# Prompt attention: query tiles walked from both ends alternately

**Profiler page.** One profiled execution on the slowest core, in us unless ns is written; L12 is line 12 of the kernel. 1 busy time (PEld: TensorE's weight loads), 2 busy tenths in 40 slices (PEclk: granted clock), 3 DMA queues, 4 the chain that ended last, 5 costly groups with the idle time before them and its releaser, 6 DMA issues. The chain is left out here.

```text
span 3660.3 us, 63882 instructions
## 1 busy us (share of the span) xinstructions
PE 3387.4 (93%) x26683; PEld 2926.8 (80%) x26683; DVE 1500.9 (41%) x2722; ACT 864.9 (24%) x1625; POOL 642.4 (18%) x433
## 2 busy tenths in 40 slices
PE   8898897898778869999999998999998999999999
PEld 5666666554446649999999997888878999999999
DVE  4465666422466663322222323534424332322322
ACT  2233222111356622211111112423323211111110
POOL 0000000203000004222212223221113322222221
PEclk9899999899799979999999999999999999999999
DMA  2000000303200041211111112111113111111111
GB/s 104 16 24 10 26 8 14 128 27 82 81 1 1 1 161 47 70 63 52 45 40 40 52 35 96 41 54 66 38 69 123 50 54 36 50 35 43 49 40 66
DMA packets 77729, 186.30 MB, mean 51 GB/s; under 512 B 28412, under 2 KB 42556, under 8 KB 75468
## 3 DMA queue, kind: packets, MB, share of 16 engines
q1 hardware_dynamic: 60892, 141.85, 11.2%
q0 software_dynamic: 12272, 40.38, 3.5%
q10 hardware_dynamic: 4352, 1.05, 0.1%
HBM read 159.45 MB, written 27.92 MB: 51 GB/s over the span
## 5 line engine op out<-in xcount | busy, mean ns | idle before, releaser
L190 PE MATMUL ps<-ff_x,ff_wh 128*128 128x384 f32 (+1 forms) x3960 | 775.3, 329 | 0.0
L190 PEld LDWEIGHTS ps<-ff_x,ff_wh 128*128 128x128 f32 x3960 | 669.0, 188 | 0.8
L190 PE MATMUL ps<-ff_x,ff_wl 128*128 128x384 f32 (+1 forms) x2112 | 465.9, 329 | 0.0
L190 PEld LDWEIGHTS ps<-ff_x,ff_wl 128*128 128x128 f32 x2112 | 361.0, 188 | 0.0
L552 DVE TENSOR_TENSOR resid<-resid,ps 128x384 f32 (+1 forms) x240 | 113.4, 528 | 390.3 <-PE ps L190 390.3
L190 PE MATMUL ps<-ff_hh,ff_dh 128*128 128x384 f32 (+1 forms) x1056 | 234.0, 330 | 9.3 <-DVE ff_hl L544 4.6
L190 PE MATMUL ps<-ff_hh,ff_dl 128*128 128x384 f32 (+1 forms) x1056 | 233.7, 329 | 0.0
L190 PE MATMUL ps<-ff_hl,ff_dh 128*128 128x384 f32 (+1 forms) x1056 | 233.4, 329 | 0.0
L539 DVE TENSOR_TENSOR ff_prod<-ff_silu,ps 128x384 f32<-128x384 f32 x132 | 62.3, 527 | 349.5 <-PE ps L190 349.5
L273 POOL TENSOR_TENSOR ff_wl<-ff_w,ff_wh 128x1024 fp32r<-128x1024 f32 x44 | 111.9, 2543 | 500.4 <-ACT ff_wh L415 500.4
L190 PEld LDWEIGHTS ps<-ff_hh,ff_dh 128*128 128x128 f32 x1056 | 180.6, 188 | 11.0 <-DVE ff_hl L544 5.8
(11 more groups left out here) (601 smaller groups left out, 6152.6 us busy)
## 6 DMA issues: line engine op xcount, KB each, us to landing
ff_w<-in_wg SPq DMA_DIRECT2D x44, 512.0 KB, 3.2
ff_w<-in_wu SPq DMA_DIRECT2D x44, 512.0 KB, 3.2
ff_wd<-in_wd POOLq DMA_DIRECT2D x48, 256.0 KB, 3.1
ff_wd<-in_wd POOLq DMA_DIRECT2D x32, 320.0 KB, 3.4
rw_w<-in_w_rwkv SPq DMA_DIRECT2D x14, 512.0 KB, 3.3
ns_past<-in_cache_slc SPq DMA_DIRECT2D x48, 128.0 KB, 2.2
np_w<-in_w_nsa SPq DMA_DIRECT2D x8, 652.0 KB, 7.8
resid<-in_x SPq DMA_DIRECT2D x1, 4352.0 KB, 14.7
```

The lines of the kernel that those rows point to most:

```text
L190: mm = pe.matmul(g.ps[:, bank + c, 0:n], w[:, k, :], x[:, o:o + n], start=(first and i == 0), stop=(last and i == 2))
```

**Old kernel.**

| | before |
|---|---|
| median of 3 runs | 3665.02 us (3663.47 to 3665.56) |
| the profiled execution's own time | 3661.75 us |
| its span in the profile | 3660.3 us |
| TensorE (PE) busy in the span | 3387.4 us, 93% |
| VectorE (DVE), ScalarE (ACT) busy in the span | 1500.9 us, 864.9 us |
| the stage, about 952 to 1285 us: PE, DVE, ACT busy | 267.22, 209.86, 187.56 us of 333 us |

**Computes.**

```python
NSA_HEADS, NSA_KV, HEAD_DIM, WINDOW, Q_BLOCK = 8, 2, 64, 512, 128
# for each block of 128 queries:
o_cmp = softmax(q @ kc, where cmp_end <= tq) @ vc                    # 63 compressed keys
o_slc = softmax(q @ k_sel, where k_pos <= tq) @ v_sel                # selected blocks: 16 of 16, so all keys so far
o_win = softmax(q @ k_win, where tq - WINDOW < wp <= tq) @ v_win     # sliding window
o = g[..., 0:1] * o_cmp + g[..., 1:2] * o_slc + g[..., 2:3] * o_win
```

**Change tried.** The list of pairs is built anew: two head groups (t, r) of tile 7, then alternately one of the tiles 7, 6, 5, 4 and one of the tiles 0, 1, 2, 3, and two head groups of tile 3 at the end; each head group keeps its two parts in a row. Long tiles (4 to 7) sum into bank 6 and short ones into bank 7, and the waits and the places of `store` follow the new order.

```diff
-    pairs = [(t, r, part) for t in range(8) for r in range(4) for part in range(2)]
+    long, short = [(t, r) for t in (7, 6, 5, 4) for r in range(4)], [(t, r) for t in (0, 1, 2, 3) for r in range(4)]
+    units = long[0:2] + [u for two in zip(long[2:], short) for u in two] + short[14:16]
+    pairs = [(t, r, part) for t, r in units for part in range(2)]
+    last_of = {t: pairs.index((t, 3, 1)) for t in range(8)}
+    finished = sorted(range(8), key=lambda t: last_of[t])
+    bank_of = lambda t: 6 if t >= 4 else 7
+    ahead = {6: 7, 5: 6, 4: 5, 1: 0, 2: 1, 3: 2}
...
-                if r == 0 and part == 0 and t >= 2:
-                    pe.wait_ge(stored, t - 1)
+                if r == 0 and part == 0 and t in ahead:
+                    pe.wait_ge(stored, finished.index(ahead[t]) + 1)
...
-                        mm = pe.matmul(g.ps[64 * gr:64 * gr + 64, 6 + t % 2, r * P:r * P + P], v, probT[part][:, gr * n + s, :],
+                        mm = pe.matmul(g.ps[64 * gr:64 * gr + 64, bank_of(t), r * P:r * P + P], v, probT[part][:, gr * n + s, :],
...
-                dve.wait_ge(summed, 8 * t + 8)
+                dve.wait_ge(summed, last_of[t] + 1)
...
-                if y % 8 == 1 and y > 8:
-                    store(y // 8 - 1)
+                for t in finished:
+                    if last_of[t] == y - 2:
+                        store(t)
...
-            store(7)
+            for t in finished:
+                if last_of[t] >= len(pairs) - 2:
+                    store(t)
```

More of the change, by code:

```diff
@@ L1162, in store @@
             def store(t):
-                dve.wait_ge(summed, 8 * t + 8)
+                dve.wait_ge(summed, last_of[t] + 1)
                 for gr in range(2):
                     for par in range(2):
-                        of = g.ps[64 * gr:64 * gr + 64, 6 + t % 2, :].rearrange("p (c r b) -> p c r b", r=2, b=P)[:, :, par, :]
+                        of = g.ps[64 * gr:64 * gr + 64, bank_of(t), :].rearrange("p (c r b) -> p c r b", r=2, b=P)[:, :, par, :]
                         m = dve.tensor_copy(g.act[64 * par:64 * par + 64, 2 * gr:2 * gr + 2, t * P:t * P + P], of)
```

**Predicted.** The prediction took each step to be bound by its chain through one score buffer, not TensorE's total work. Joints of about 7 us plus clock 3 us net, less about 1 us of drain, gave 9 us slower: 3674 us, range 3660 to 3687.

**After the run.** The kernel needs nearly the same time, 0.26% more.

The changed kernel takes 3674.68 us (median of 14 runs, 3665.55 to 3680.13), the kernel before 3665.07 us beside it; the ratio is 1.0026 with a 95% interval of 1.0018 to 1.0033, about 9.6 us slower. The profiled execution took 3670.45 us.

A forecast was written before the change was run, and what follows sets the result against it.

The forecast's parts named there:

- No step is bound by TensorE before: Whole stage: each step lasts as long as its chain of scores, maximum, exponential, move and second exponential; no gain from mixing.
- A short head group's first step becomes 4.1 us: Short step after a long pair: hiding that pair's transposes and value sums makes about 4.1 us of TensorE work.
- The joints: Short first steps behind long pairs: 1.1 us net for each of four tile 0 groups, 0.6 for tile 1; about 7 us.
- The return of 0.5 us: Long step behind a tile 0 group: it loses one move from its chain, 0.5 us back.
- 0.6 us net: Joint loss counted for tile 1, beside almost nothing for tiles 2 and 3.
- 2.6 us by the estimate: Tile 0's first step at full clock, by estimate, where it took 3.43 us at half clock.
- The clock costs 3 us net: Stage start: short tiles lose some 5 us now; two long head groups there, bound by TensorE, lose 5 to 15 us.
- A shorter drain returns 1 us: Stage end: the drain behind a short last pair is shorter, returning about 1 us.
- the strongest way to not slower: Dense long groups raise the clock within some 10 us, 5 us come back, ending at 3662 us; chance within 0.2% 0.30.

**Why the prediction came out at the right time, on partly wrong terms.**

The words first. A head group is worked through as two pairs, part 0 and then part 1; tiles 4 to 7 are long, tiles 0 to 3 short. A step is the time from the scores of one pair to those of the next, so a head group has a first and a second step.

The forecast was 3674 us (3660 to 3687), about 9 us slower; measured were 3674.7 us and 9.6 us slower. **The main cause is the clock of TensorE inside the alternation, which the prediction did not have.** Where a long head group follows a short one, TensorE has only the short pairs' small transposes and sums to hide under the long chain of maximum and exponentials, and sits idle for 1.5 to 3.0 us behind tiles 0 to 2. Behind most of the longer gaps its granted clock fell to 0.50 (1.2 of 2.4 GHz), and the next step took 6.8 to 7.6 us in place of 6.03: seven such steps, 9.3 us in the trace. With matmuls of no use laid into the gaps and nothing else changed, those steps came back to 6.03 us, the stage from 346.5 us (344.4 in a second trace) to 337.2 us, and the kernel to 3666.5 us (0.9999 of before, 0.9986 to 1.0012), where the changed kernel beside it took 3673.9 us.

Point by point:

- *No step is bound by TensorE before, each by its chain, so nothing is to be gained from mixing.* Right in direction: in the changed kernel, too, the scores behind every long step were released by an exponential. Three long steps, the first ones of the second head groups of tiles 4 to 6, became 1.05 to 1.16 us shorter, as VectorE's copying out of a finished tile (1.72 us) moved from them to the first head groups of these tiles; the drain aside, no other long step became more than 0.5 us shorter.
- *A short head group's first step becomes 4.1 us, bound by TensorE.* Right: 3.97 to 4.19 us for tile 0, with no idle time ahead of the next scores.
- *The joints, the places where a short head group follows a long one and carries its transposes and sums, cost 7 us net.* Too much. With the gaps filled, leaving out half of the long pairs' part 0 sums shortened the short first steps by 4.9 us, so the joints have a price. Against before, where tile 0 ran at half clock, those steps grew by only 3.7 us in sum, and long first steps behind the first two head groups fell by 3.2 us (78.29 to 75.07): 0.5 us net. The return of 0.5 us for a long step behind a tile 0 group was right (6.34 to 5.89, 5.78 to 5.30), but steps behind tile 1 returned 0.2 us too. For tile 1 the trace before has first steps at full clock without a joint, 3.48 and 3.55 us; in the changed kernel those two took 3.78 us, 0.2 to 0.3 us more, where 0.6 us net were counted. What a first step of tile 0 takes at full clock without a joint, 2.6 us by the estimate, no run showed.
- *The clock costs 3 us net, all of it at the start, where two long head groups become bound by TensorE.* This is the step that failed. The start came out about even: the two long head groups there took 29.3 us where 25.2 us were needed before (4.1 us), and part 1 of tiles 0 to 2, now at full clock, returned 5.2 us. Nor were those long groups bound by TensorE: it sat idle for 4.99 us ahead of their second scores, and an exponential released each set behind the first. The fall inside the stage was left out, since the middle of the stage before stood at 1.00. The sign was there: the argument that long steps are bound by their chain means that TensorE idles as soon as there is less to hide, and the trace of before shows half clock where the pairs are short (0.50 from 952 to 975 us).
- *A shorter drain returns 1 us.* About, but nothing of it was left: the last step was 8.9 us longer than an undisturbed step of its kind before (14.95 against 6.03) and 7.3 us in the changed kernel (12.78 against 5.45), which returns 1.6 us, and a half-clock step of tile 3 took 1.5 us back.

So the right time was luck, from two errors that cancel: 9.3 us missed in the middle, and 10 us forecast for joints and start that were nearly nothing net. What the forecast named as the strongest way to not slower, short tiles at full clock with 5 us back beside smaller joint losses, did come about, and the kernel was slower all the same. A descending order without alternation, which has the long start but no gaps of that kind, took 3667.3 us (1.0010, 1.0001 to 1.0019), and that too says that the alternation is the larger part.

What stays open: 30 more such matmuls behind the very first scores, added to those in the gaps, gave 3660.3 us (0.9982, 0.9971 to 0.9994), but the traced stage was no shorter. The stage began between 946.8 and 955.4 us in the traces, behind code that no kernel here changed, so one trace does not settle differences of a few microseconds over the whole span.

**What to carry to other kernels.**

When a reorder leaves the work alone, look not only for the steps that become bound by another engine, but for the steps in which TensorE now has too little to do: an idle stretch costs nothing itself where the chain is elsewhere, and still costs the step behind it if the clock falls (6.03 us became 7.51 here). Mixing long and short work can be expected to pay where one of them is bound by the engine that the other leaves free; that is an argument which no run here tested, and here both hang on the same kind of chain. When gaps are filled to hold a clock, size the filling from a measured one. A first filling was sized at 61 ns a matmul and each took 114: the steps behind the gaps won 9.4 us in the trace, the overrun steps gave back 7.6, and the kernel took 3679.7 us, no less than without filling.

**What the runs showed of the hardware.**

In the alternation the granted clock fell to half behind idle stretches of TensorE of 2.0 to 3.0 us, and not behind each: of ten gaps of 1.76 to 3.00 us seven were followed by a fall in one execution of the changed kernel and six in the other; where extra matmuls had cut them to 0.24 to 1.32 us, none was. The length of one gap does not decide it: the same gap of 3.00 us was followed by a fall in one of the two executions and not in the other, and in the kernel before, one of 2.13 us was followed by scores at full clock, and one of 1.38 us by scores at half (1.57 us for what took 0.92 beside it). The Trainium skill's page "TensorE: Matmul & The Clock Gate", Part 1, says that "the default state is throttled, and activity releases the throttle", and that the count of slow matmuls at a kernel's start varies from run to run. The traces agree with the first by the half-clock short tiles (0.57 from 1250 to 1300 us) at the end of the descending order. They show such a spread at the stage's start, where the first step of the changed kernel took 7.20 us at a mean clock of 0.87 in one execution and 9.10 us at 0.50 in the other, and in the falls, seven and six at partly different steps.

A fall was short, and the idle time of its step did not absorb it: at a mean clock of 0.77 TensorE's busy time in a step rose from 4.70 to 6.22 us, and the step from 6.03 to 7.51. The scores, which the chain of maximum and exponentials waits for, took 2.23 us there in place of 1.35. Matmuls whose results nothing reads held the clock too: with the gaps filled it was 1.00 in all windows from 1000 to 1200 us, where the changed kernel had 0.90 to 0.97.
